# Gate products of a one-hot weight build: from eight ScalarE operations a group to two VectorE operations, with 16-bit operands

**Profile.** The page is one execution under the profiler, slowest core; times in us unless marked ns, Lnnn a source line. Parts: engine busy times, 40 slices in busy tenths (PEclk is TensorE's granted clock), DMA queues, the critical chain, the costliest instruction groups (busy, mean ns, idle before and its releaser), DMA issues.

```text
span 4114.4 us, 43940 instructions
## 1 busy us (share of the span) xinstructions
PE 3472.6 (84%) x15340; PEld 1928.6 (47%) x15340; DVE 2654.8 (65%) x5144; ACT 997.8 (24%) x2241; POOL 1468.6 (36%) x1155
## 2 busy tenths in 40 slices
PE   8988998899998899993778876969867598888685
PEld 3445675688887544441334342424323243333232
DVE  1993463233223488698975973887788667777777
ACT  3324232322222211115496380000000000000000
POOL 2220000012110012354343243656655656566652
PEclk9998697799999999996889988989989799899887
DMA  3110000111102235887968979989988999999995
GB/s 104 51 41 6 1 1 1 72 47 47 63 32 88 94 118 189 289 323 236 306 223 275 315 251 362 375 289 354 364 311 304 330 370 351 331 351 350 340 344 188
DMA packets 323966, 873.03 MB, mean 212 GB/s; under 512 B 30120, under 2 KB 96168, under 8 KB 319024
## 3 DMA queue, kind: packets, MB, share of 16 engines
q0 software_dynamic: 154256, 560.01, 37.8%
q1 hardware_dynamic: 139552, 222.25, 15.6%
q10 hardware_dynamic: 29952, 88.09, 6.0%
HBM read 801.03 MB, written 69.21 MB: 212 GB/s over the span
## 4 chain that ended last, share of the span: by engine, by line
DMA 24%; DVE 16%; PE 10%; ACT 7%; issue 4%; POOL 4%; SPq 1%; DVEq 1%; ACTq 0%
DMA tiles<-v,expert_ids 10%; DMA tiles<-u,expert_ids 7%; DVE tiles L1652 4%; PE ps L1239 4%; POOL tiles L1147 3%; DVE row_t_pairs L1658 3%; ACT score_out L1355 3%; DMA ring_extra<-u,expert_ids 2%; ACT tiles L1354 2%; PE ps L1196 2%; DMA shared_64k<-h_kept 2%; DVE tiles L1625 1%; PE ps L65 1%; PE ps L66 1%; PE ps L67 1%
## 5 line engine op out<-in xcount | busy, mean ns | idle before, releaser
L1282 PE MATMUL ps<-shared_64k 128*128 128x512 f32 x2048 | 943.9, 624 | 300.3 <-ACT score_out L1416 265.7
L1239 PE MATMUL ps<-tiles 128*128 128x512 f32 x2048 | 925.4, 611 | 3.3 <-DMA tiles<-u_t 3.3
L1147 POOL DMA_INDIRECT tiles<-u,expert_ids x437 | 536.1, 1227 | 751.8 <-DVE hidden_sums L1652 371.3
L1282 PEld LDWEIGHTS ps<-shared_64k 128*128 128x128 f32 x2048 | 408.1, 201 | 835.0 <-issue 549.3
L1147 POOL DMA_INDIRECT tiles<-v,expert_ids x438 | 534.8, 1221 | 520.3 <-DVE row_t_pairs L1658 383.5
L1658 DVE SCALAR_TENSOR_TENSOR row_t_pairs<-tiles,hidden_sums,row_t_pairs 128x1024 f32<-128x1024 f32 x432 | 550.4, 1281 | 186.9 <-DMA tiles<-v,expert_ids 184.0
L1239 PEld LDWEIGHTS ps<-tiles 128*128 128x128 f32 x2048 | 399.7, 197 | 497.4 <-issue 497.4
L1652 DVE CUSTOM_DVE_ANT_0 tiles<-tiles 128x1024 f32<-128x1024 f32 x437 | 530.8, 1220 | 151.8 <-DMA tiles<-u,expert_ids 147.3
L785 POOL TENSOR_TENSOR strip_lo<-strip_f,strip_hi 128x3072 f16<-128x3072 f32 x15 | 90.2, 6014 | 825.5 <-ACT strip_f L758 825.5
L65 PE MATMUL ps<-strip_hi,x_hi_t 128*128 128x256 f16 x1024 | 279.9, 273 | 15.2 <-DVE strip_lo L818 10.5
L66 PE MATMUL ps<-strip_lo,x_hi_t 128*128 128x256 f16 x1024 | 279.9, 273 | 0.0
(11 more groups left out here) (263 smaller groups left out, 5234.0 us busy)
## 6 DMA issues: line engine op xcount, KB each, us to landing
tiles<-u_t ACTq DMA_DIRECT2D x128, 512.0 KB, 6.8
shared_64k<-v SPq DMA_DIRECT2D x256, 256.0 KB, 6.4
weights_kept<-shared_64k SPq DMA_DIRECT2D x16, 2048.0 KB, 25.8
shared_64k<-weights_kept SPq DMA_DIRECT2D x128, 256.0 KB, 8.7
strip_f<-strips SPq DMA_DIRECT2D x15, 1536.0 KB, 6.3
h_kept<-ln_sb ACTq DMA_DIRECT2D x80, 256.0 KB, 5.8
shared_64k<-h_kept POOLq DMA_DIRECT2D x76, 256.0 KB, 6.5
w_f<-w_t SPq DMA_DIRECT2D x30, 512.0 KB, 3.6
```

The lines of the kernel that those rows point to most:

```text
L1147: nc.gpsimd.indirect_dma_start(ring[R_SLOT[n]], None, A["u" if r < NSEL else "v"], bass.IndirectOffsetOnAxis(ap=idx[:, g, e:e + 1], axis=0 ...
L1239: m = pe.matmul(ps[:, bank, :], ut[u % NUT][:, k, :], x1t[:, k, :], start=k == 0, stop=k == KD - 1)
L1282: m = pe.matmul(ps[:, 4 + t, :], pr[j % NPR][:, P * t:P * t + P], vt[i], start=i == 0, stop=i == GB - 1)
```

**Old kernel.**

| of the profiled execution | |
|---|---|
| its own time / its span | 4116.23 us / 4114.4 us |
| busy share PE, VectorE, ScalarE, GpSimd | 84%, 65%, 24%, 36% |
| VectorE starts windows 0 to 3 (L1596) at | 1901.4, 2058, 2191.22, 2358.03 us |
| VectorE goes on after windows 0 and 1 at about | 1993, 2154 us |
| last weight matmul starts (L1257) | 2459.3 us |
| eight table blocks (128 matmul rows of L1239) that TensorE runs without a wait, from 2291.20 us | 56.70 us |
| 1900 to 2000 us: busy PE, VectorE, ScalarE, DMA | 73%, 84%, 95%, 75% |
| 3400 to 3600 us: busy PE, VectorE, ScalarE, DMA | 86%, 71%, 5%, 93% |

**Reference program.**

```python
def peer_ffn(x, w_q, sub_k1, sub_k2, u_tab, v_tab):      # x: 1024 tokens x 1024
...
    s1 = jnp.einsum('thc,nc->thn', q[:, :, 0], sub_k1)   # 8 heads, 128 keys
    s2 = jnp.einsum('thc,nc->thn', q[:, :, 1], sub_k2)
    v1, i1 = lax.top_k(s1, 16)
    v2, i2 = lax.top_k(s2, 16)
...
    top_s, top_j = lax.top_k(cand_s, 16)                 # of the key sums
    idx = jnp.take_along_axis(cand_i, top_j, axis=-1)    # i1 * 128 + i2
    g = jax.nn.softmax(top_s, axis=-1)
...
        act = gelu(einsum('cd,ced->ce', xb, u_tab[ib]))  # 128 picks a token
        return einsum('ce,ced->cd', gb * act, v_tab[ib])
```

**Patch.** The picks and gates, turned to one column a token (`picks_t`), become 16-bit values, and so does the row of key numbers (`iota16`). ScalarE no longer multiplies: it copies the turned gates twice, once rounded to 16 bits and once in 32 bits, and VectorE subtracts to get the low part. For each group VectorE now does both one-hot comparisons, a drain, and both gate products, four tokens an operation; the column of one token's values is read as an operand of step 0 along the 128 keys. One semaphore for the group is left, raised by the last product.

The diff, without the names of the semaphores:

```diff
...
@@ -1334,26 +1334,10 @@
         def pick_copies(w):
             act.wait_ge(tri_mm, w + 1)
             if w:
-                act.wait_ge(w_mm, 32 * w)
-                act.wait_ge(o_done, 32 * w)
+                act.wait_ge(a_done, 32 * w)
             act.activation(pt[:, 0:2, :].rearrange("p a b -> p (a b)"), ps[:, 0, 0:2 * P], ACT.Copy).then_inc(tri_hi, 1)
-            act.activation(gh16[:], ps[:, 0, 2 * P:3 * P], ACT.Copy, scale=GS)
             act.activation(pt[:, 2, :], ps[:, 0, 2 * P:3 * P], ACT.Copy, scale=GS).then_inc(tri_hi, 1)
-            act.wait_ge(tri_hi, 2 * w + 2)
-            act.activation(pt[:, 3, :], gh16[:], ACT.Copy).then_inc(tri_out, 1)
-            act.wait_ge(tri_lo, w + 1)
-            act.wait_ge(tri_out, w + 1)
-
-        def gated(w, q):
-            n = 32 * w + q
-            act.wait_ge(o_done, n + 1)
-            if n >= 4:
-                act.wait_ge(w_mm, n - 3)
-            for t in range(4):
-                tok = slice(4 * q + t, 4 * q + t + 1)
-                act.activation(ah[:, n % 4, t, :], o1[:, n % 4, t, :], ACT.Copy, scale=pt[:, 3, tok])
-                ins = act.activation(o1[:, n % 4, t, :], o1[:, n % 4, t, :], ACT.Copy, scale=pt[:, 2, tok])
-            ins.then_inc(a_done, 1)
+            act.activation(M["gate_t"][:], ps[:, 0, 2 * P:3 * P], ACT.Copy, scale=GS).then_inc(tri_out, 1)
 
         def weights_out(w, q):
             n = 32 * w + q
@@ -1379,13 +1363,9 @@
                     if w == 3:
                         exps(5)
                     pick_copies(w)
-                    for q in range(4):
-                        gated(w, q)
                 if at <= u < at + 8:
                     for q in range(4 * (u - at), 4 * (u - at) + 4):
                         weights_out(w, q)
-                    for q in range(4 * (u - at) + 4, min(4 * (u - at) + 8, 32)):
-                        gated(w, q)
             act.wait_ge(h_mm, u + 1)
             if u >= 4:
                 act.wait_ge(h_st[u % 4], 16 * (u // 4))
@@ -1592,17 +1572,23 @@
         def onehots(w, q):
             n = 32 * w + q
             if q == 0:
-                dve.wait_ge(tri_hi, 2 * w + 2)
-                nc.vector.tensor_tensor(pt[:, 2, :], pt[:, 2, :], gh16[:], ALU.subtract).then_inc(tri_lo, 1)
+                dve.wait_ge(tri_out, w + 1)
+                nc.vector.tensor_tensor(pt[:, 3, :], M["gate_t"][:], pt[:, 2, :], ALU.subtract)
+                if w == 0:
+                    nc.vector.tensor_copy(M["iota16"][:], iota[:])
+                dve.drain()
             if n >= 4:
                 dve.wait_ge(w_mm, n - 3)
-            keys = iota[:].rearrange("p (o n) -> p o n", o=1).to_broadcast([P, 4, NKEY])
-            for f, dst in ((1, o2), (0, o1)):
-                ins = nc.vector.tensor_tensor(
-                    dst[:, n % 4, :, :],
-                    pt[:, f, 4 * q:4 * q + 4].rearrange("p (t o) -> p t o", o=1).to_broadcast([P, 4, NKEY]), keys,
-                    ALU.is_equal)
-            ins.then_inc(o_done, 1)
+            keys = M["iota16"][:].rearrange("p (o n) -> p o n", o=1).to_broadcast([P, 4, NKEY])
+
+            def column(f):
+                return pt[:, f, 4 * q:4 * q + 4].rearrange("p (t o) -> p t o", o=1).to_broadcast([P, 4, NKEY])
+
+            nc.vector.tensor_tensor(o1[:, n % 4, :, :], column(0), keys, ALU.is_equal)
+            nc.vector.tensor_tensor(o2[:, n % 4, :, :], column(1), keys, ALU.is_equal)
+            dve.drain()
+            nc.vector.tensor_tensor(ah[:, n % 4, :, :], o1[:, n % 4, :, :], column(2), ALU.mult)
+            nc.vector.tensor_tensor(o1[:, n % 4, :, :], o1[:, n % 4, :, :], column(3), ALU.mult).then_inc(a_done, 1)
 
         def product(j):
             dve.wait_ge(w_in[j // 4 % (NPR // 4)], 64 * (j // NPR + 1))
@@ -1801,7 +1787,8 @@
                 ("st", "bn_st", [P, 2, 6], F32), ("mv", "bn_mv", [P, 2], F32), ("rstd", "rstd", [P, 3], F32),
                 ("idx_all", "expert_ids", [P, ND, NSEL], U32), ("gg_all", "gates", [P, 2, NSEL], F32),
                 ("hid_all", "hidden_sums", [P, 2, NSEL], F32), ("pick", "picks", [P, 2, 3, NSEL], F32),
-                ("pick_t", "picks_t", [P, 4, P], F32), ("gh16", "gate_hi", [P, P], F16),
+                ("pick_t", "picks_t", [P, 4, P], F16), ("gate_t", "gates_t", [P, P], F32),
+                ("iota16", "iota_16", [P, NKEY], F16),
                 ("big", "shared_64k", [P, 16384], F32), ("hl", "row_t_pairs", [P, 2, 2, D], F16),
                 ("ln", "ln_sb", [P, 2, D], F32), ("stage", "score_out", [P, 2 * H * NKEY], F32),
                 ("sco", "scores_in", [P, 2 * H * NKEY], F32), ("extra", "ring_extra", [P, D], F32),
```

More of the change, by code:

```diff
@@ L996, in ffn @@
         M[n] for n in "kt iota cand v16 ix top pos posf".split())
-    idx, gg, hid, pick, pt, gh16 = (M[n] for n in "idx_all gg_all hid_all pick pick_t gh16".split())
+    idx, gg, hid, pick, pt = (M[n] for n in "idx_all gg_all hid_all pick pick_t".split())
     gx, gsum = M["gx"], M["gsum"]
@@ L1018, in ffn @@
     h_st = [sem(f"h_stored{i}") for i in range(4)]
-    tri_mm, tri_hi, tri_out, tri_lo = (sem(n) for n in "tri_mm tri_hi tri_out tri_lo".split())
-    o_done, a_done, w_mm, w_out, w_st = (sem(n) for n in "onehots gated w_mm w_out w_stored".split())
+    tri_mm, tri_hi, tri_out = (sem(n) for n in "tri_mm tri_hi tri_out".split())
+    a_done, w_mm, w_out, w_st = (sem(n) for n in "gated w_mm w_out w_stored".split())
     w_in = [sem(f"w_in{i}") for i in range(NPR // 4)]
```

**Effect.** The kernel now needs 2.5% more time.

The changed kernel takes 4220.36 us (4216.15 to 4274.21), the kernel before 4129.75 us (a fourth execution, of 4114.93 us, stands beside the three above); the ratio is 1.0254, with a 95% interval from 1.0201 to 1.0307. It is about 2.5% slower. The profiled execution took 4216.15 us, its span is 4214.4 us.

A forecast was written before the change was run, and what follows sets the result against it. It took VectorE's fixed order to bound the windows after the change, 3.75 us a group, 120 us a window against some 92. Chained, the last weight matmul starts 92 us later: 4133 + 92, about 4225 us, range 4180 to 4265.

The forecast's parts named there:

- ScalarE set the pace before: Four windows, kernel before: ScalarE's eight gate products of about 396 ns take 3.17 us a group, 405 us for 128 groups.
- 0.60 us for each product and comparison: VectorE in the windows: products and 16-bit comparisons keep about 0.60 us for 512 elements, as each reads a step-0 value.
- 0.15 us for the drain: VectorE, each group: the added drain costs an estimated 0.15 us, within 3.75 us for a group and its row.
- The chain of the windows: Windows 1 to 3 start at 2086, 2240 and near 2430 us; the last weight matmul starts some 92 us later.
- Nothing is given back later: Second phase: it waits for the stored matrix, its own limits are untouched, so nearly all of the 92 us shows.
- The way to the other side: VectorE's 16-bit operations at double rate, near 0.33 us; TensorE sets the pace, end near 4110 us; chance of faster 0.11.

**Why the prediction was right.**

**Main cause.** The change takes eight gate products for each group of four tokens off ScalarE and gives VectorE two products and a drain in place of them, in the four windows in which the matrix of gate weights is built, where every group stands beside a gathered row. VectorE's operations stayed at 0.60 us from start to start although all their operands had become 16-bit, since one operand reads a single token's value with step 0, the same element again and again, along 128 keys. So a group and its row went from 2.40 to 3.77 us on VectorE. Its work in the window phase (from the start of window 0 to the first product of the second phase) grew by 163.2 us. Of these, 68.0 went into time in which VectorE had been idle before, nearly all of it its 66.8 us of waiting for TensorE's weight matmuls. The rest made the phase longer, 716.7 us instead of 621.5, which is 95.2 of the 100.0 us lost. When the same operations read that operand at step 1, one element after the other, they took 0.34 us, a group and its row 2.70 us, and the phase 584.9 us.

**ScalarE set the pace before.** Right as to the engine, too high in the figure. The forecast gave ScalarE eight products of 396 ns for a group, 3.17 us, and 405 us for all. These are lengths of records that overlap: the products started every 0.29 us, so a group took 2.34 us and all of them some 300. Even so ScalarE, which also copies the sums out of PSUM, was busy for 95% of the stretch from 1900 to 2000 us, and its products were 53.6% of window 2's chain of waits. The sum of the forecast began with the measured 92 us of a window and not with the 3.17, so the outcome doesn't rest on it. After the change VectorE no longer waits for TensorE's weight matmuls, and TensorE waits 239.9 us for VectorE's products, where it had waited 181.4 us for ScalarE.

**0.60 us for each product and comparison.** Right, and it decided the outcome. The forecast took this pace from the 32-bit comparisons and from the lack of any faster row with such an operand. With the 16-bit comparisons alone, and ScalarE still multiplying, they took 684 and 682 ns in the records and the phase of the windows stayed at 621.4 us against 621.5. The Trainium skill ("Vector Engine (DVE) Microarchitecture Reference", performance modes) says that a two-source operation on 16-bit operands that reads one element again and again ran at the single rate, and that one which reads a row again and again ran at the double rate. The traces agree with both: 684 ns recorded and 0.60 us from start to start with the step-0 column, about 420 ns and 0.34 us with a row at step 1.

**0.15 us for the drain.** Right: between the comparisons and the products, where the drain stands, it is 0.76 us from start to start instead of 0.60, so a group and its row took 3.77 us against 3.75 forecast.

**The chain of the windows.** Right within 6 us. The forecast put windows 1 to 3 to 2086, 2240 and about 2430 us; they began at 2089.5, 2241.6 and 2435.4. The last weight matmul came 95 us later, 92 were forecast. With one of the two products left out, the window phase was 77.2 us shorter than in the changed kernel, and 128 operations of 0.60 us are 76.8. The product and the drain that were left made it only 18.0 us longer than before the change, as they fill VectorE's old waits: the first 68 us or so of the added work were free, and what lay beyond them showed in full.

**Nothing is given back later.** Right. The forecast let nearly all of the delay stand at the end, as the second phase waits for the stored matrix. From its first product on VectorE, which came 97.5 us later than before, to the end the kernel took 1594.1 us, and 1591.6 before.

**The way to the other side.** The forecast named as the strongest rival that the 16-bit operations run at the double rate. Its sizes were sound, but its condition wasn't met. With the repeated value read at step 1, the operations took 0.34 us where 0.33 was put down, a group and its row the 2.70 us forecast, and the profiled execution 4093.6 us where about 4110 was forecast; the median was 4131.56 us where the kernel before had 4177.28. That run had a fixed key in place of the tokens' picks, so it is no version of the kernel. TensorE was to set the pace there; in window 2 it was still mostly VectorE.

**What to carry to other kernels.**

Work moved off a limiting engine is free only as far as the engine that takes it has room in that stage: VectorE's 65% over the whole span hid windows in which a group and its row needed 2.40 us of it, while window 0 went at 2.9 us a group (92 us for 32). Here the work that fitted into that engine's waits was free, and all beyond them showed in full. The busy time of a group of rows can also mislead where records overlap; the distance from start to start is what adds up. Before counting on narrower operands for speed, look at how each operand is walked: one that repeats a single value along the innermost dimension kept 16-bit operations of this kernel at the pace of 32-bit ones. To judge a change to one stage amid executions that scatter by more than the effect, cut the trace at marks that every version has, and compare that stage.

**What the runs showed of the hardware beyond the expected.**

TensorE's granted clock was lower where it waited more: from the start of window 0 to that of window 2 its mean was 0.81 of full speed in the changed kernel and 0.86 before, both a mixture of the two levels, 1.2 and 2.4 GHz. The windows view of the changed kernel, with PE, its weight loads, VectorE, ScalarE and GpSimd, then clock, DMA share and GB/s:

```profile
1903.55:2241.56 338.01, 232.05 (x892) 117.02 (x893) 299.44 (x575) 54.45 (x97) 95.42 (x82) 0.81 0.70 230
2241.56:2554.10 312.54, 232.06 (x894) 116.03 (x893) 304.98 (x610) 53.27 (x93) 89.98 (x80) 0.85 0.70 232
```

From window 2 to the last weight matmul it was 0.85 against 0.91 before; VectorE is busy for 304.98 of 312.54 us there. The same number of matmuls kept TensorE busy 232.05 us in the first stretch where 214.88 were enough before. TensorE was waiting for VectorE in these stretches, so this is more likely a result of the slower windows than a cause. The runs vary the clock only together with VectorE's work, but VectorE was idle for about as long in the changed kernel's window phase (99.6 us at a mean clock of 0.83) as with the repeated value read at step 1 (101.7 us at 0.89), so the lower clock added no wait that VectorE shows.
